# The output projection's first quarter among the last attention heads and the layer norm, and narrower stationary operands in the DeltaNet inverse

## What was changed

The output projection's first quarter is issued after the layer norm's first sums and before the transposes of heads 6 and 7; ScalarE and VectorE split the weights of its second quarter among the steps of these heads. The layer norm subtracts the mean and squares in halves of 128 frames, multiplies by the reciprocal in halves of the channels, and some steps change places. In the DeltaNet layer the write strength beta moves from two VectorE multiplies per head into the exponent (`gate_cb` holds ln(beta) plus the cumulative gate), and one multiply serves two heads. The matmuls that complete the inverse use only the stationary columns that are needed: 96 and 64 of 128, and in `left_out` blocks of 32 (twice as many matmuls) or 64. The constant `mask_fox` is gone.

```diff
             select(triu[:], [[1, P]], 0, -1)
-            link(pool.memset(mask_fox[:], 0.0))
-            select(mask_fox[:], [[-1, P]], 0, 1, fill=NEG)
-            for n, v in enumerate((EPS, P * EPS)):
+            for n, v in enumerate((EPS, P * EPS, TINY)):
                 link(pool.memset(eps[:, n:n + 1], v))
...
                     steps[0] = fox_act(act)
-                if s.name == "out0b" and here.starts:
-                    tick(steps, 8)
+                ahead = s.name == "out0b" and here.starts
+                if ahead:
+                    tick(steps, 3)
+                    for h in range(2):
+                        split_hi(G, 1, g.kc, h)
+                    tick(steps, 5)
                 if s.deltanet and b == 0:
...
 
+                        if ahead and c == 0:
+                            return
                         if c < NCH - 1:
...
             yield from upto(clock, EARLY(13))
+            exps(3)
             high(2)
-            exps(3)
             yield from upto(clock, LATE(13))
-            act.wait_ge(ln_dve, 1)
-            nc.scalar.activation(u_sq[:], conv[:], ACT.Square).then_inc(ln_act, 1)
+            for t in range(TT):
+                act.wait_ge(ln_dve, t + 1)
+                part = slice(t * P, (t + 1) * P)
+                nc.scalar.activation(u_sq[:, :, part], conv[:, :, part], ACT.Square).then_inc(ln_act, 1)
             yield from upto(clock, EARLY(14))
...
             yield from upto(clock, EARLY(15))
-            act.wait_ge(ln_pe, 2)
+            act.wait_ge(ln_pe, 4)
             for t in range(TT):
-                last = nc.scalar.activation(rms[:, t * P:(t + 1) * P], aux[2 * t + 1][:, 384:512], ACT.Sqrt,
+                last = nc.scalar.activation(rms[:, t * P:(t + 1) * P], aux[2 * t][:, 384:512], ACT.Sqrt,
                                             bias=eps[:, 0:1], scale=1.0 / 1024)
...
             yield from upto(clock, EARLY(16))
-            act.wait_ge(ln_dve, 3)
+            act.wait_ge(ln_dve, 4)
             ln_high(0)
             yield from upto(clock, LATE(16))
+            act.wait_ge(ln_dve, 5)
             ln_high(1)
...
             act.wait_ge(gg_pe, 1)
+            nc.scalar.activation(gate_cb[:], gate_b[:], ACT.Ln, bias=eps[:, 2:3])
             nc.scalar.activation(gate_c[:].rearrange("p t h -> p (t h)"), aux[1][:, 0:64], ACT.Copy).then_inc(gg_act, 1)
...
                 row = bass.ds(SV * j + h, 1)
-                nc.scalar.activation(L[:, h, 0], L[:, h, 0], ACT.Exp, scale=-1.0, bias=gate_c[:, 0, row])
-                last = nc.scalar.activation(L[:, h, 1:3], L[:, h, 1:3], ACT.Exp, scale=-1.0, bias=gate_c[:, 1, row])
+                nc.scalar.activation(L[:, h, 0], L[:, h, 0], ACT.Exp, scale=-1.0, bias=gate_cb[:, 0, row])
+                last = nc.scalar.activation(L[:, h, 1:3], L[:, h, 1:3], ACT.Exp, scale=-1.0, bias=gate_cb[:, 1, row])
                 if h % 2:
...
 
-        def y_copy(act, j, a, need):
+        def y_copy(act, j, a, need, n):
             act.wait_ge(gd_pe[a], NP * j + need)
...
                 act.wait_ge(og_ready, 4)
-            nc.scalar.activation(ys[:, a], aux[a][:, 0:T], ACT.Copy).then_inc(gd_act[a], 1)
+            nc.scalar.activation(ys[0:n, a], aux[a][0:n, 0:T], ACT.Copy).then_inc(gd_act[a], 1)
 
...
                     steps[0] = fox_dve(dve)
-                if s.name == "out0b" and here.starts:
-                    tick(steps, 8)
+                ahead = s.name == "out0b" and here.starts
+                if ahead:
+                    tick(steps, 4)
+                    for h in range(2):
+                        split_lo(G, 1, g.kc, h)
+                    tick(steps, 4)
                 if s.deltanet and b == 0:
...
             yield from upto(clock, EARLY(13))
-            dve.wait_ge(ln_pe, 1)
             for t in range(TT):
+                dve.wait_ge(ln_pe, t + 1)
                 part = slice(t * P, (t + 1) * P)
                 mean = aux[2 * t][:, 384:512].unsqueeze(1).to_broadcast([P, CT, P])
-                last = nc.vector.scalar_tensor_tensor(conv[:, :, part], mean, -1.0 / 1024, conv[:, :, part],
-                                                      ALU.mult, ALU.add)
-            last.then_inc(ln_dve, 1)
+                nc.vector.scalar_tensor_tensor(conv[:, :, part], mean, -1.0 / 1024, conv[:, :, part],
+                                               ALU.mult, ALU.add).then_inc(ln_dve, 1)
             yield from upto(clock, LATE(13))
+            normed(3)
             low(2)
-            normed(3)
             yield from upto(clock, LATE(15))
-            dve.wait_ge(ln_act, 2)
+            dve.wait_ge(ln_act, 3)
             nc.vector.reciprocal(rstd[:], rms[:]).then_inc(ln_dve, 1)
-            dve.wait_ge(ln_dve, 2)
-            nc.vector.tensor_tensor(conv[:], conv[:], rstd[:].unsqueeze(1).to_broadcast([P, CT, T]), ALU.mult)\
-                .then_inc(ln_dve, 1)
             low(3)
+            dve.wait_ge(ln_dve, 3)
+            for half in range(2):
+                cs = slice(4 * half, 4 * half + 4)
+                nc.vector.tensor_tensor(conv[:, cs], conv[:, cs], rstd[:].unsqueeze(1).to_broadcast([P, 4, T]), ALU.mult)\
+                    .then_inc(ln_dve, 1)
             yield from upto(clock, LATE(16))
...
                 dve.wait_ge(gd_act[a], NA * j + A_DL)
-                for b in range(2):
-                    h = 2 * a + b
-                    row = bass.ds(SV * j + h, 1)
-                    nc.vector.scalar_tensor_tensor(L[:, h, 0], aux[a][:, 0:P], gate_b[:, 0, row], L[:, h, 0],
-                                                   ALU.mult, ALU.mult)
-                    last = nc.vector.scalar_tensor_tensor(L[:, h, 1:3].rearrange("p n c -> p (n c)"), aux[a][:, P:3 * P],
-                                                          gate_b[:, 1, row], L[:, h, 1:3].rearrange("p n c -> p (n c)"),
-                                                          ALU.mult, ALU.mult)
-                last.then_inc(gd_dve[a], 1)
+                heads = L[:, 2 * a:2 * a + 2].rearrange("p b n c -> p b (n c)")
+                nc.vector.tensor_tensor(heads, aux[a][:, 0:3 * P].unsqueeze(1).to_broadcast([P, 2, 3 * P]), heads,
+                                        ALU.mult).then_inc(gd_dve[a], 1)
             inverse = invert(dve, j)
...
                 if s.name == "out0b" and here.starts:
-                    for _ in steps[0]:
-                        pass
+                    tick(steps)
                 if s.deltanet and b == 0:
...
                 for c in range(NCH):
+                    if s.name == "out0b" and here.starts and c == 1:
+                        for _ in steps[0]:
+                            pass
                     pe.wait_ge(hi_ready, 8 * G + 2 * c + 2)
...
                 for t in range(TT):
+                    if first:
+                        pe.wait_ge(ln_act, t + 1)
                     for c in range(CT):
-                        last = mm(aux[2 * t + first][:, 384:512], ones[:], src[:, c, t * P:(t + 1) * P],
+                        last = mm(aux[2 * t][:, 384:512], ones[:], src[:, c, t * P:(t + 1) * P],
                                   start=c == 0, stop=c == CT - 1)
-                last.then_inc(ln_pe, 1)
+                    last.then_inc(ln_pe, 1)
 
...
             yield from upto(clock, 12)
+            outputs(2)
             pe.wait_ge(conv_step, CONV_W * CONV_DVE)
...
             ln_sums(conv, 0)
-            outputs(2)
             yield from upto(clock, 13)
             turn(3)
-            yield from upto(clock, 14)
+            ln_sums(u_sq, 1)
             outputs(3)
-            pe.wait_ge(ln_act, 1)
-            ln_sums(u_sq, 1)
 
...
                         right = XT[:, h, t].rearrange("p (r w) -> p r w", w=64)[:, :, 32:64]
-                        last = mm(aux[a][:, 64 * q:64 * q + 64], L[:, h, 2 * t], right, start=True, stop=True)
+                        last = mm(aux[a][0:96, 64 * q:64 * q + 64], L[:, h, 2 * t, 0:96], right, start=True, stop=True)
                 last.then_inc(gd_pe[a], 1)
...
                 pe.wait_ge(gd_act[a], NA * j + A_Y5)
-                left_out(mm, a)
+                left_out(mm, a, 5)
             for a in range(SQ):
...
                         h, q = 2 * a + b, 2 * b + t
-                        last = mm(aux[a][:, 64 * q:64 * q + 64], L[:, h, 2 * t], XT[:, h, t, 64:P], start=True, stop=True)
+                        last = mm(aux[a][0:64, 64 * q:64 * q + 64], L[:, h, 2 * t, 0:64], XT[:, h, t, 64:P], start=True, stop=True)
                 last.then_inc(gd_pe[a], 1)
...
                 pe.wait_ge(gd_act[a], NA * j + A_Y6)
-                left_out(mm, a)
+                left_out(mm, a, 6)
             for a in range(SQ):
...
 
-        def left_out(mm, a):
-
+        def left_out(mm, a, level):
+
+            n, w = (96, 32) if level == 5 else (64, 64)
             for b in range(2):
                 for t in range(TT):
-                    q = 2 * b + t
```

(23 more changed lines are left out.)

## The computation

```python
# layer 0
def fox_conformer_mixer(h, w_in, f_bias, conv_w, conv_b, ln_g, ln_b, w_out):
    ...
    a_out = forgetting_attention(q, k, v, log_f)          # 8 heads, two query blocks of 128
    u = glu_val * jax.nn.sigmoid(glu_gate)
    u = causal_depthwise_conv(u, conv_w) + conv_b
    u = jax.nn.silu(layer_norm(u, ln_g, ln_b))
    return jnp.concatenate([a_out, u], axis=-1) @ w_out
# layer 1, per head and chunk
    decay = jnp.exp(jnp.where(tril, gcum[..., :, None] - gcum[..., None, :], -jnp.inf))
    kb = kc * bc[..., None]                                # bc = sigmoid(b), gcum = cumsum(g)
    lower = jnp.where(strict, jnp.einsum("nbhid,nbhjd->nbhij", kb, kc) * decay, 0.0)
    a_mat = lower + jnp.eye(CHUNK)
    sol = lax.linalg.triangular_solve(a_mat, rhs, left_side=True, lower=True, unit_diagonal=True)
```

## Where the time went without the edit

| | |
|---|---|
| time, median of 3 runs | 2803.24 us (2801.25 to 2803.93) |
| the profiled execution's own time | 2803.98 us |
| its span | 2802.2 us |
| TensorE matmul (PE) busy | 2738.0 us, 98% of the span |
| TensorE weight load (PEld) busy | 2397.6 us, 86% |
| VectorE (DVE) busy | 1888.2 us, 67% |
| ScalarE (ACT) busy | 1404.3 us, 50% |
| GpSimd (POOL) busy | 525.7 us, 19% |
| mean granted TensorE clock | 0.992 of full speed |

### Its profile

The page is one execution under the profiler, slowest core; times in us unless marked ns, Lnnn a source line. Parts: engine busy times, 40 slices in busy tenths (PEclk is TensorE's granted clock), DMA queues, the critical chain, the costliest instruction groups (busy, mean ns, idle before and its releaser), DMA issues. The chain is left out here.

```text
span 2802.2 us, 42581 instructions
## 1 busy us (share of the span) xinstructions
PE 2738.0 (98%) x15859; PEld 2397.6 (86%) x15859; DVE 1888.2 (67%) x2464; ACT 1404.3 (50%) x2139; POOL 525.7 (19%) x475
## 2 busy tenths in 40 slices
PE   8999999999999999999999999989999999999998
PEld 6878888888888888887978879879888888888887
DVE  5899675555555557788688787885766555555545
ACT  5567554444444444564473663744444444444444
POOL 0000241121211115211020110210431212111214
PEclk9999999999999999999999999999999999999999
DMA  6554355555555555555455554563555565555543
GB/s 214 167 180 144 127 188 188 191 185 194 184 191 187 188 184 186 179 207 174 143 190 167 181 161 144 198 202 116 195 183 192 181 194 191 184 194 183 192 170 131
DMA packets 246075, 501.08 MB, mean 179 GB/s; under 512 B 10919, under 2 KB 11528, under 8 KB 244648
## 3 DMA queue, kind: packets, MB, share of 16 engines
q1 hardware_dynamic: 237504, 473.99, 51.4%
q0 software_dynamic: 5616, 24.75, 2.6%
q10 hardware_dynamic: 2808, 0.38, 0.1%
HBM read 491.64 MB, written 7.44 MB: 178 GB/s over the span
## 5 line engine op out<-in xcount | busy, mean ns | idle before, releaser
L1010 DVE TENSOR_TENSOR w_lo<-raw,w_hi 128x1024 fp32r<-128x1024 f32 (+1 forms) x912 | 1147.0, 1292 | 665.1 <-ACT w_hi L576 663.5
L576 ACT ACTIVATE w_hi<-raw 128x1024 fp32r<-128x1024 f32 (+1 forms) x912 | 907.2, 1037 | 917.2 <-PE acc L1886 907.8
L1893 PE MATMUL acc<-xs,w_hi 128*128 128x512 f32 x5120 | 1276.9, 397 | 30.9 <-DVE ut L1016 15.6
L1893 PEld LDWEIGHTS acc<-xs,w_hi 128*128 128x128 f32 x5120 | 937.5, 190 | 221.4 <-issue 21.0
L1886 PEld LDWEIGHTS acc<-xs,w_lo 128*128 128x128 f32 x5120 | 665.1, 191 | 38.7 <-DVE w_lo L1010 9.9
L1886 PE MATMUL acc<-xs,w_lo 128*128 128x256 f32 x5120 | 684.3, 283 | 6.1 <-DVE w_lo L1010 6.0
L1893 PE MATMUL acc<-hs,w_hi 128*128 128x512 f32 x1920 | 465.8, 391 | 1.6 <-ACT w_hi L576 1.6
L1893 PEld LDWEIGHTS acc<-hs,w_hi 128*128 128x128 f32 x1920 | 350.3, 188 | 68.0 <-ACT w_hi L576 1.8
L583 ACT ACTIVATE tmp<-acc 128x256 f32<-128x256 f32 x448 | 169.0, 382 | 276.2 <-PE acc L1886 217.0
L1886 PEld LDWEIGHTS acc<-hs,w_lo 128*128 128x128 f32 x1920 | 251.4, 191 | 12.6
L1886 PE MATMUL acc<-hs,w_lo 128*128 128x256 f32 x1920 | 255.3, 283 | 0.0
(11 more groups left out here) (303 smaller groups left out, 1529.8 us busy)
## 6 DMA issues: line engine op xcount, KB each, us to landing
raw<-in_w_in SPq DMA_DIRECT2D x136, 1024.0 KB, 5.2
raw<-in_w_gate SPq DMA_DIRECT2D x88, 1024.0 KB, 5.2
raw<-in_w_up SPq DMA_DIRECT2D x88, 1024.0 KB, 5.1
raw<-in_w_down SPq DMA_DIRECT2D x64, 1024.0 KB, 5.0
raw<-in_w_out SPq DMA_DIRECT2D x48, 1024.0 KB, 5.1
raw<-in_w_down SPq DMA_DIRECT2D x32, 768.0 KB, 4.3
L<-g_rows POOLq DMA_DIRECT2D x4, 1536.0 KB, 9.5
I<-g_rows POOLq DMA_DIRECT2D x4, 1536.0 KB, 6.7
```

Of the source, the lines that this page charges most:

```text
L576: nc.scalar.activation(w_hi[:, c % 2, k], raw[:, c, k], ACT.Copy).then_inc(hi_ready, 2 if kc == 1 else 1)
L1010: nc.vector.tensor_tensor(w_lo[:, c % 2, k], raw[:, c, k], w_hi[:, c % 2, k].bitcast(F32), ALU.subtract).then_inc(lo_ready, 2 if kc == 1 e ...
L1893: mm(acc[:, m, :], w_hi[:, c % 2, k, cols], r[:, kk], start=kk == 0, stop=end, skip_group_check=True)
```

## Expected

TensorE, busy for 98% of the span, was taken to bound the kernel; 16 us from the DeltaNet inverse and 2 us from attention's end made 18 us, so 2785 us, range 2778 to 2796.

## On the chip

New time over old: 0.9916, so faster.

| | before | after |
|---|---|---|
| time, median of 6 runs each | 2803.05 us | 2779.28 us (2777.84 to 2780.93) |
| ratio, 95% interval | | 0.9916 (0.9903 to 0.9929) |
| profiled execution: own time, span | 2803.98, 2802.2 us | 2779.25, 2777.5 us |
| PE busy | 2738.0 us | 2717.8 us |
| DVE busy | 1888.2 us | 1882.6 us |

What follows compares the result with a forecast made beforehand.

Steps and rivals of the forecast that it cites:

- the largest term: DeltaNet inverse: f32 matmuls with fewer stationary columns save 20 us, of which 16 us should stay.
- the merged multiply: DeltaNet, VectorE: one multiply for two heads, taken as off the path because TensorE is the busy engine; no gain.
- the 128 stationary columns set the pace: DeltaNet inverse: half the moving columns save nothing (0.108 and 0.111 us), so pace is proportional to the wider side.
- four fifths: DeltaNet inverse: share of the 20 us expected to stay, as VectorE and ScalarE follow TensorE closely; 16 us.
- the two kinds with 64: DeltaNet inverse: 64 stationary columns save 0.054 us on 128 instructions and on another 128, 13.8 us.
- the doubled 32 by 32 ones: DeltaNet inverse: 128 instructions becoming 256 of 32 by 32 save at most 6.9 us, at worst nothing; taken as 3.
- attention's end: End of attention: first projection quarter fills the 2.86 us wait, TensorE waits longer before the third quarter; 2 us gained.

## Looking back

### Why the prediction came out as it did

The prediction was 2785 us, a gain of 18 us; measured were 2779.28 us, 24. The direction and the cause of the largest term were right; the merged multiply was wrongly given nothing. The main cause of the outcome is that the f32 matmuls of the DeltaNet inverse got cheaper with fewer stationary columns: that part alone gave 14.6 us (10.1 to 19.4), and in the trace it took 15.5 us off the DeltaNet stretch of 732.9 us. The second is the merged VectorE multiply, which alone gave 10.7 us (6.7 to 14.6) and which the prediction had put at nothing.

- **Right: the 128 stationary columns set the pace.** The prediction read this from 64 and 128 moving columns taking nearly the same, 0.108 and 0.111 us, and took the pace as proportional to the columns. Measured per instruction are 0.083 us for 96 columns, 0.062 for 64 and 0.032 for 32, where strict proportion gives 0.081, 0.054 and 0.027. The number of contraction rows did not count: 16 instructions with 64 stationary and 64 moving columns take 1.14 us with 64 rows and 1.15 with 128. The Trainium skill, "TensorE: Matmul & The Clock Gate", section "LDWEIGHTS (loading the stationary operand)", has the load go by columns and not by rows, at columns / 1.2 ns; an estimate from this is 107, 80, 53 and 27 ns. The pace in the trace agrees to 1 ns at 128 columns and lies 3 to 9 ns above it at the narrower ones. The profile's duration of a single load is longer, 192, 165 and 138 ns for 128, 96 and 64 columns, but falls by the same 27 ns for each 32 columns.
- **Right in sum, by other terms.** Forecast for these matmuls were 20 us, of which four fifths, 16, should stay because VectorE and ScalarE follow closely. The groups in fact got shorter by 17.8 us (3.2 for 96 columns, where 3.4 was forecast, 10.0 for the two kinds with 64, where 13.8 was, and 4.6 for the doubled 32 by 32 ones, where 3 was). The large matmuls ahead of the groups with 32 and 64 columns gave back 2.5 us. With the columns alone PE's waits in the stretch stayed at 30.6 us, where they had been 30.9: nothing was lost to the other engines. That 16 forecast and 15.5 measured lie so close is luck: a sum some 2 us too large met a deduction for something that did not happen.
- **Right in size: attention's end.** The prediction had the first quarter fill the old wait and a longer wait come ahead of the third, for 2 us in all; the trace shows 2.4 in the changed kernel and 2.3 with this part alone. The first quarter filled the old wait of 2.86 us, but ahead of the third quarter TensorE waits 3.39 us for ScalarE's split, which stands behind eight Silus, and the 16 matmuls behind the wait take 5.55 us at a granted clock of 0.72. With that split moved ahead of the Silus the wait was 0.53 us, the matmuls ran at full clock and the way through attention's end took 4.5 us less again: that is what the change left on the table. That the 1.7 us of clock in it hang on the wait is not shown; each kernel was traced once.
- **Wrong: "the merged VectorE multiply and the new logarithm lie off the path, as TensorE is the busy engine".** In the trace VectorE runs its instructions in the program's order, and among them it waits for the diagonal blocks of L to come back from memory: 25.9 us in four sets before, 5.9 after. The weight splits and the sums that free TensorE's accumulators stand behind that wait, so TensorE pays a part of it: with the multiply merged alone its waits in the stretch fell by 5.5 us, while VectorE's for the blocks fell by 20.5. The multiply saves only 0.43 us in each of 16 steps, but it stands ahead of the round trip of the blocks. In the first set L was complete 0.4 us sooner against the weight splits, and the round trip took 12.0 us in place of 16.8, of which 3.1 us were won on the way out and 1.7 on the way back. With 0.43 us of idle work (a multiply whose result nothing uses) put back ahead of each multiply of L the wait was 26.2 us and the ratio 1.0005 (0.9994 to 1.0016); with the same work a few steps later the wait was 2.7 us and 5.9 us of gain stayed (3.1 to 8.4).

How much of the 9.2 us that the merged multiply took off the stretch comes from the granted clock by chance is not shown: in slices of 10 us the stretch lost 6.8 us to lower clock before and 3.4 us with the multiply merged alone; a low place came and went also with attention's end alone changed (6.8 to 3.4), so it does not hang on the merge alone. Without it the merge is worth 5.8 us, close to the 5.5 us by which TensorE's waits fell. In the stretches of the trace that they touch, the three parts alone sum to 27.0 us (15.5, 9.2 and 2.3) and all together gave 26.7 (24.3 and 2.4); the time shows 24, and the profiled execution of the changed kernel came 1.8 us later to attention's end. Where those 1.8 us come from is open. The clock does not explain them in sum: up to there each trace has two places below full clock behind the first 30 us, worth 3.4 us in both (before over 140 to 150 and 220 to 230 us, after over 200 to 210 and 250 to 270). With the columns alone changed, which touches nothing there, the layer norm's first sums also started 1.4 us later. The times of the three parts alone sum to 29.8 us, each with an interval of several us.

That the blocks' transfers are slowed by the weight load beside them is read from the order of issue. In five kernels with four sets each, GpSimd waited 4.40 to 5.15 us for the stores wherever a weight load had gone out 0.59 to 0.97 us ahead of the end of their issue (before, and with the idle work ahead of the multiplies), and 1.86 to 2.07 us wherever it went out at most 0.24 us ahead or later (the changed kernel, the multiply merged alone, and the idle work behind). No kernel was run with the weight loads held back, so that link is not isolated. The Trainium skill, "DMA: Bandwidth & Descriptors", section "Queues, rings and completion order", says that each DMA engine takes turns between the queues it has work for, packet by packet. No run here shows the turns.

### What to carry to other kernels

On a busy engine, ask of each small matmul which side sets its pace: if halving the moving side changed nothing, the stationary columns do, and those that hold zeros or aren't read can be cut. Here TensorE got the time of the cut columns back, all but what the large matmuls ahead gave up, as no wait grew. Before an edit on another engine is put at nothing, look for a transfer that its result starts and that the same in-order engine later waits for: 0.4 us ahead of a round trip decided over five microseconds of stall. When a wait is filled with work taken from behind it, look where that work stood, since a new wait can open there: here one of 3.39 us, with 1.6 us of slow clock behind it.

### What the runs showed of the hardware

- A row of 32 f32 instructions with 32 by 32 blocks takes 1.20 us and one of 16 with 64 by 64 blocks 1.14 us: twice as many instructions of a quarter of the size cost about the same, and a fixed cost per instruction, if there is one, is at most 0.032 us.
- A row of four large matmuls takes 0.09 us longer to the next start when a group with 32 or 64 stationary columns follows (1.02 us) than when one with 128 does (0.93 us).
- The granted clock fell behind a wait of 3.39 us (16 matmuls in 5.55 us, 3.92 at full clock) and not behind one of 0.53 us. With attention's end alone changed it fell behind the wait of 1.89 us ahead of the second quarter (5.50 us) and not behind the next, of 1.78 us (3.92 us); in the changed kernel, and with the third quarter's split moved ahead, the same wait of 1.89 us had no fall behind it (3.89 and 3.87 us). The length of the last wait alone does not decide.
- The same round trip of the diagonal blocks cost VectorE 6.61 us or 1.05 us of waiting, with L complete 0.4 us sooner against the weight splits in the second case. The wait for its eight stores was 4.40 us or more in every set where a load of 1 MB went out 0.59 us or more ahead of the end of their issue, and 2.07 us or less where it went out at most 0.24 us ahead.
